# Two hybrid layers: the order of attention steps, gate pieces and branch mixing

**Profile.** One profiled execution on the slowest core, in us unless ns is written; L12 is line 12 of the kernel. 1 busy time (PEld: TensorE's weight loads), 2 busy tenths in 40 slices (PEclk: granted clock), 3 DMA queues, 4 the chain that ended last, 5 costly groups with the idle time before them and its releaser, 6 DMA issues.

```text
span 2636.0 us, 43744 instructions
## 1 busy us (share of the span) xinstructions
PE 2414.9 (92%) x18398; PEld 2290.4 (87%) x18398; DVE 1736.1 (66%) x2880; ACT 1222.8 (46%) x1909; POOL 359.0 (14%) x370
## 2 busy tenths in 40 slices
PE   2979989999889899999799999999899999897998
PEld 1968989998779799998699877999898999776998
DVE  4744877877557758776576667766777755564444
ACT  3443445545444455463544445544644534445443
POOL 1010121001001210010320111301101301102101
PEclk9988989999989999998799989999999999997999
DMA  6723876675436848774277523676542665321552
GB/s 278 264 96 114 295 262 221 252 279 207 177 128 222 292 174 303 272 258 149 96 287 279 201 96 112 242 286 240 210 174 96 239 210 175 112 96 65 194 190 81
DMA packets 74110, 522.32 MB, mean 198 GB/s; under 512 B 8214, under 2 KB 8250, under 8 KB 12730
## 3 DMA queue, kind: packets, MB, share of 16 engines
q1 hardware_dynamic: 73914, 519.53, 54.4%
HBM read 518.45 MB, written 1.05 MB: 197 GB/s over the span
## 4 chain that ended last, share of the span: by engine, by line
PE 78%; DVE 8%; DMA 6%; ACT 4%; POOL 2%; issue 1%; SPq 0%; POOLq 0%; DVEq 0%; ACTq 0%
PE banks_b L448 14%; PE banks_b L449 14%; PE banks_b L450 14%; PE banks_a L592 5%; PE banks_a L594 5%; PE banks_a L593 5%; DMA raw<-in_w_mg 4%; DVE w L1648 3%; PE banks_b L484 2%; PE banks_b L485 2%; PE banks_b L483 2%; PE banks_b L466 2%; PE banks_b L467 2%; PE banks_b L472 1%; PE banks_a L627 1%; ACT w L1135 1%
## 5 line engine op out<-in xcount | busy, mean ns | idle before, releaser
L1648 DVE TENSOR_TENSOR w<-raw,w 128x1024 fp32r<-128x1024 f32 (+1 forms) x716 | 832.6, 1206 | 369.4 <-ACT w L1135 369.0
L448 PE MATMUL banks_b<-h,w 128*128 128x256 f32 x3208 | 928.4, 289 | 27.8 <-POOL h L2341 19.3
L449 PE MATMUL banks_b<-h,w 128*128 128x256 f32 x3208 | 917.5, 286 | 0.0
L450 PE MATMUL banks_b<-h,w 128*128 128x256 f32 x3208 | 917.2, 286 | 0.0
L1135 ACT ACTIVATE w<-raw 128x1024 fp32r<-128x1024 f32 (+1 forms) x716 | 693.3, 1017 | 345.0 <-DMA raw<-in_w_mg 104.1
L448 PEld LDWEIGHTS banks_b<-h,w 128*128 128x128 f32 x3208 | 625.0, 195 | 35.8 <-issue 25.6
L449 PEld LDWEIGHTS banks_b<-h,w 128*128 128x128 f32 x3208 | 625.4, 195 | 3.6 <-issue 3.4
L450 PEld LDWEIGHTS banks_b<-h,w 128*128 128x128 f32 x3208 | 625.0, 195 | 0.0
L1665 DVE CUSTOM_DVE_ANT_0 raw<-raw,c_rows 128x1024 f32<-128x1024 f32 x288 | 380.7, 1358 | 49.0 <-DMA raw<-in_w_ada 22.6
L592 PE MATMUL banks_a<-y,w 128*128 128x256 f32 x1056 | 300.5, 285 | 1.0 <-DVE w L1648 1.0
L594 PE MATMUL banks_a<-y,w 128*128 128x256 f32 x1056 | 299.4, 284 | 0.0
(11 more groups left out here) (359 smaller groups left out, 3426.6 us busy)
## 6 DMA issues: line engine op xcount, KB each, us to landing
raw<-in_ada_w SPq DMA_DIRECT2D x96, 1024.0 KB, 5.0
raw<-in_ffn_in SPq DMA_DIRECT2D x88, 1024.0 KB, 5.0
raw<-in_w_ada SPq DMA_DIRECT2D x48, 1024.0 KB, 5.0
raw<-in_w_up SPq DMA_DIRECT2D x44, 1024.0 KB, 5.2
raw<-in_ffn_out SPq DMA_DIRECT2D x44, 1024.0 KB, 4.9
raw<-in_w_in SPq DMA_DIRECT2D x40, 1024.0 KB, 4.9
raw<-in_w_mg SPq DMA_DIRECT2D x24, 1024.0 KB, 5.3
raw<-in_w_down SPq DMA_DIRECT2D x22, 1024.0 KB, 4.9
```

Source lines behind the costliest of these rows:

```text
L448: pe.e.matmul(out, w[:, k, 0, c], act[:, k0 + k, 0, :], start=(k == 0), stop=False)
L449: pe.e.matmul(out, w[:, k, 0, c], act[:, k0 + k, 1, :], start=False, stop=False)
L450: m = pe.e.matmul(out, w[:, k, 1, c], act[:, k0 + k, 0, :], start=False, stop=(k == kts - 1))
L1648: dve.e.tensor_tensor(lo, raw, hi.bitcast(F32), ALU.subtract).then_inc(*up("dve_w_lo", t, z))
```

**Old kernel.**

| what | value |
|---|---|
| time, median of 3 runs | 2621.45 us (2621.14 to 2625.19) |
| profiled execution: its time, its span | 2637.82 us, 2636.0 us |
| TensorE matmul busy | 2414.9 us (92%) |
| VectorE busy | 1736.1 us (66%) |
| ScalarE busy | 1222.8 us (46%) |
| GpSimd busy | 359.0 us (14%) |
| chain that ended last | TensorE 78%, VectorE 8%, DMA 6%, ScalarE 4% |

**Reference program.**

```python
q = x_mod @ w_in            # split into the inputs of the three attentions
o_ret = head_group_norm(retention(rq, rk, rv)) * silu(rg)
o_gla = rms_norm(gla(gq, gk, gv, log_a)) * silu(gg)
o_fox = forgetting_attention(rms_norm(fq), rms_norm(fk), fv, f_logit)
mixed = sum(sigmoid(x_mod @ w_mg[n] + b_mg[n]) * (o[n] @ w_br[n]) for n in (0, 1, 2))
x = x + gate * (mixed @ w_o)        # then a convolutional feed-forward part
```

**Patch.** In `hybrid` of every engine's program the order is new. Second-attention pieces (`gk`, `gv`, `gq`) and the pieces of the output gates (`rg`, `gg`) come between the steps of the first two attentions, mostly one piece between two steps. The heads' norm is split into functions for mean, square, scale and gain, so that these can stand apart. The gate pieces of the first branch run inside the third attention; their result is kept as it is and gets its sigmoid later. The mixing goes branch by branch, a block of the third branch is rounded while the next is multiplied, and the mixing has five buffers in place of three.

```diff
         class Mix:
             c = Carve()
-            g = c.tile_sets(3, 2)
+            c.n = Hybrid.mix_at
+            g = c.tile_sets(5, 2)
# TensorE, hybrid: before rq, rk, rv, rg, nar, gq, gk, gv, ret steps, gla_gate, gg, gla steps, fq, fk, fv
+                narrow()
+                swap("rk", 1)
+                piece("rv", 0, 4, out("rv", 0), tm=True)
+                gla_gate()
+                ret_scores(0)
+                ret_scores(1)
+                piece("rv", 1, 5, out("rv", 1), tm=True)
+                ret_scores(2)
+                ret_scores(3)
+                ret_values(0)
+                ret_values(1)
+                project(("gk", l), "w_in", (l, 9), hk, ("dve_out", "gk", l), tm=True)
+                ret_values(2)
+                ret_values(3)
+                gla_decays()
+                piece("gv", 0, 10, out("gv", 0), tm=True)
+                for k in range(2):
+                    head_mean(("ret", l), q.o["ret"], k, lambda t: ("ret", l, t))
+                turn_decays(("fox", l), q.ff)
+                piece("gv", 1, 11, out("gv", 1), tm=True)
+                for k in range(2):
+                    head_square(("ret", l), k, 1, scratch)
+                cumulate(("fox", l), q.lf_tm)
+                project(("gq", l), "w_in", (l, 8), hk, ("act_out", "gq", l))
+                gla_states()
+                piece("rg", 0, 6, ("act_out", "rg", l, 0))
+                for hd in range(HEADS):
+                    gla_values(hd)
+                piece("rg", 1, 7, ("act_out", "rg", l, 1))
+                for k in range(2):
+                    head_square(("gla", l), k, 1, scratch)
+                piece("gg", 0, 12, ("act_out", "gg", l, 0))
+                piece("gg", 1, 13, ("act_out", "gg", l, 1))
+                piece("fq", 0, 14, out("fq", 0))
+                piece("fq", 1, 15, out("fq", 1))
+                fox_mean("fq", 0)
+                piece("fk", 0, 16, out("fk", 0))
+                fox_mean("fq", 1)
...
+                def mix_gate(n, c):
+                    project(("mg", l, c, n), "w_mg", (l, 4 * n + c), hk, ("act_out", "mg", l, c, n, 1))
+                def branch(n, c):
+                    take(("br", l, c, n), "w_br", (l, n, c), 4 * PC, 4)
+                    bank = claim(proj, "piece", "br", l, c, n)
+                    gemm_fm(("br", l, c, n), bank, y, ("branch", l), kts=4, k0=4 * n)
+                    bank.freed = [("dve_mixed", l, c, n)]
+                attend(("fox", l), 8, fox_scores, lambda i: i % 2 + 1, q.p, q.pt, fox_values, "act_out", lambda i: ("act_exp", "fox", l, i),
+                       {2 * c + 1: (lambda c=c: mix_gate(0, c)) for c in range(4)})
                 book.close("pe", ("mixer", l))
+                for n in (1, 2):
+                    for c in range(4):
+                        mix_gate(n, c)
+                        branch(n - 1, c)
                 for c in range(4):
-                    for n in range(3):
-                        project(("mg", l, c, n), "w_mg", (l, 4 * n + c), hk, ("act_out", "mg", l, c, n, 1))
-                        take(("br", l, c, n), "w_br", (l, n, c), 4 * PC, 4)
-                        ...
+                    branch(2, c)
# ScalarE, hybrid: the mixing
+                def mixed_out(c):
+                    for t in (2 * c, 2 * c + 1):
+                        act.wait_ge(*at("pool_step", "mix", l, c, 2))
+                        round_tile(h[:, t, 0, :], t1[:, t, :], "mixed", l, t)
...
                 for c in range(4):
+                    ahead("br", l, c, 2)
+                    if c:
+                        mixed_out(c - 1)
+                mixed_out(3)
# GpSimd, hybrid
+                for c in range(4):
+                    mix(1, c)
+                for c in range(4):
+                    mix(2, c)
+                    if c:
+                        rests(c - 1)
+                rests(3)
```

More of the change, by code:

```diff
@@ L333, in build, with gate @@
             c = Carve()
-            g = c.tile_sets(3, 2)
+            c.n = Hybrid.mix_at
+            g = c.tile_sets(5, 2)
+            def gate(n, c):
+                return Mix.g[(4 * n + c) % 5]
         class Ffn:
@@ L629, in means, with head_mean, head_square @@
                 return bank
[L631 to L637, removed]
+            def head_mean(tag, o, k, out_key):
+                for t in (2 * k, 2 * k + 1):
+                    pe.wait_ge(*at("act_out", *out_key(t)))
+                bank = means(tag, pair(o, k), k, "mean", 1, scratch)
+                bank.freed = [("dve_step", "head_center", *tag, k)]
+            def head_square(tag, k, width, ring):
                 pe.wait_ge(*at("act_square", *tag, k))
@@ L687, in out, with piece, swap, narrow @@
                     return ("dve_out", kind, l, j)
[L689 to L711, removed]
+                def piece(kind, j, n, freed, tm=False):
+                    project((kind, l, j), "w_in", (l, n), hk, freed, tm)
+                def swap(kind, j):
+                    swap_halves((kind, l, j), (q.qa if kind == "rq" else q.ka)[:, 2 * j:2 * j + 2, :], con("swap128"))
+                def narrow():
+                    take(("nar", l), "w_in_s", (l,), KT * P)
+                    bank = claim(proj, "piece", "nar", l)
+                    gemm_fm(("nar", l), bank, h, hk, n_tiles=1)
+                    bank.freed = [("act_out", "ff", l), ("dve_out", "low", l)]
                 def ret_scores(hd):
@@ L771, in hybrid, with gla_gate @@
-                for hd in range(HEADS):
+                def gla_gate():
+                    bank = claim(scratch, "gla_gate", l)
+                    pe.wait_ge(*at("dve_out", "low", l))
+                    pe.wait_ge(*landed(f"in_wa2{l}"))
+                    for z in range(TT):
+                        m = pe.e.matmul(bank.ap[:, z * 256:(z + 1) * 256], q.low[:, z * P:(z + 1) * P], wa2_sb[:, l * 256:(l + 1) * 256])
+                    m.then_inc(*up("pe_small", "gla_gate", l))
+                    bank.freed = [("dve_step", "log_f", "gla", l)]
@@ new lines, in gla_decays @@
+                def gla_decays():
+                    bank = claim(scratch, "gla_suffix", l)
+                    pe.wait_ge(*at("dve_step", "log_f", "gla", l))
+                    pe.e.matmul(bank.ap, con("gla_suffix"), q.la).then_inc(*up("pe_small", "gla_suffix", l))
+                    bank.freed = [("act_step", "gla_decay", l)]
+                    bank = claim(scratch, "gla_chunk", l)
+                    for hp in range(2):
+                        for z in range(TT):
+                            n = 4 * hp + 2 * z
+                            m = pe.e.matmul(bank.ap[:, n:n + 2], q.la[:, z * 256 + hp * P:z * 256 + hp * P + P], con("gla_chunk"))
+                    m.then_inc(*up("pe_small", "gla_chunk", l))
+                    bank.freed = [("act_step", "gla_chunk", l)]
@@ new lines, in gla_states @@
+                def gla_states():
+                    for n in range(4):
+                        r = slice(64 * (n % 2), 64 * (n % 2) + 64)
+                        bank = claim(scratch, "state", l, n)
+                        pe.wait_ge(*at("dve_step", "gla_key", l))
+                        pe.wait_ge(*at("dve_out", "gv", l, 1))
+                        for hp in range(2):
+                            for e in range(2):
+                                hd = 2 * hp + e
+                                m = pe.e.matmul(bank.ap[64 * e:64 * e + 64, hp * P:(hp + 1) * P], q.kb[r, n // 2, hd * 64:(hd + 1) * 64],
+                                                q.vb[r, n // 2, hd * P:(hd + 1) * P])
+                        m.then_inc(*up("pe_small", "state", l, n))
+                        bank.freed = [("dve_step", "state", l, n, 1)]
@@ L788, in hybrid, with fox_mean @@
-                for j in range(2):
-                    project(("fv", l, j), "w_in", (l, 18 + j), hk, out("fv", j), tm=True)
+                def fox_mean(kind, j):
+                    pe.wait_ge(*at("act_square", kind, l, j))
+                    bank = means((kind, l), flat(rope_tmp[j]), j, "square", 1, scratch)
+                    bank.freed = [("act_step", "head_ln", kind, l, j)]
+                piece("rq", 0, 0, ("act_out", "rq", l, 0))
+                pe.wait_ge(*landed("in_const1"))
@@ new lines, in hybrid @@
+                piece("rq", 1, 1, ("act_out", "rq", l, 1))
+                swap("rq", 0)
+                piece("rk", 0, 2, ("act_out", "rk", l, 0))
+                swap("rq", 1)
+                piece("rk", 1, 3, ("act_out", "rk", l, 1))
+                swap("rk", 0)
+                narrow()
[5 more added lines that the diff above has]
+                piece("rv", 1, 5, out("rv", 1), tm=True)
@@ new lines, in hybrid @@
+                for k in range(2):
[7 more added lines that the diff above has]
+                fox_mean("fq", 1)
+                piece("fk", 1, 17, out("fk", 1))
+                fox_mean("fk", 0)
@@ L791, in fox_scores @@
```

(211 more changed lines are left out.)

237 lines of the change are left out of this document (66 added, 171 removed).

**Estimate beforehand.** TensorE, bound in the attentions by idle time and a low clock, sets the path: about 25 of 29 us back plus 5 from the handover, 30 us a layer, 60 in two, from 2621 to about 2560 us, within 2536 to 2592.

**After the run.** Change in run time: -1.4%.

The changed kernel takes 2587.07 us (2585.86 to 2589.22), 36 us less than the kernel before beside it, 2623.14 us (2621.14 to 2625.19): the ratio is 0.9856 (0.9832 to 0.9879). Its profiled execution took 2586.35 us, with a span of 2584.6 us. That is the direction and the range that were forecast, but only 0.6 of the forecast 60 us, and the parts came out quite differently.

What follows compares the result with a forecast made beforehand.

Steps and rivals of the forecast that it cites:

- First two attentions: First two attentions of a hybrid layer: weight pieces between steps take back about 17 of 19.5 us lost to idle and clock.
- Third attention: Third attention of a hybrid layer: four gate pieces inside keep the clock up, taking back about 8 of 9.6 us lost.
- Handover to the output projection: End of the mixing: tile-by-tile mixing leaves two GpSimd rests, not four, behind the last branch, saving about 5 us a layer.
- The rival: VectorE's weight rests queue behind attention steps: 20 pieces each 2 us late, 40 us a layer, 2641 us; chance of slower 0.03.

**Why the prediction was right in direction and range, and wrong in its parts.**

The main cause of the measured outcome is the new order of the first two attentions. With that order alone the kernel took 2585.86 us (2576.65 to 2595.49), with the whole change 2587.07, and the kernel before 2623 to 2629 in three sets of runs. Pieces of weights fill the waits between the attentions' steps and keep the granted clock at 1.00. Up to the third attention's first score each layer is 26.4 us shorter. In the first layer, from 100 us to that score, the kernel before lost 26.0 us in its execution of 2623.85 us, 15.9 by idle time and 10.1 by the clock; the changed kernel loses nothing there.

**First two attentions: right mechanism, mis-sized term.** The forecast read a loss of 19.5 us in four stretches of 10 us and took back some 85% of it, about 17 us a layer. Measured: 26.4 us. All of the 19.5 us went, and so did 4.3 us of smaller losses in other stretches of the same trace, which the forecast did not count. The remaining 2 us are the difference between two traces of the kernel before, whose first score came at 227.0 us in one and at 229.2 in the other.

**Third attention: the wrong step.** The forecast counted 9.6 us lost at a clock of 0.54 and 0.50 and took back about 8 us a layer with gate pieces inside. That clock belonged to the first layer of one execution of 2637.8 us, 12 to 17 us longer than the three timed beside it. In the second layer of the same execution the scores ran at full clock, in 12.7 us and not 20.4, so taking both layers to be alike was wrong by the trace at hand; a second execution, of 2623.85 us, ran both layers at 1.00. Against that one the stretch from first score to last branch grew: 121.5 to 127.0 us in the first layer, 122.8 to 123.8 in the second. With the gate pieces put behind the attention and all else as changed, that stretch took 121.5 us where the clock held and 131.5 us where it fell to 0.50, and the kernel 2578.7 us at best and 2600.6 to 2603.4 us in four of five timed executions. So gate pieces inside cost 2.3 to 5.5 us a layer where the clock would have held without them, and bring 4.5 to 7.7 us where it would have fallen. The cost is that TensorE waits twice, 2.9 us, for the bank of a gate piece that ScalarE has yet to read out, and in one layer another 3.1 us because the clock fell all the same between the third gate piece and the fourth. What the gates inside buy is steadiness: 2585.9 to 2589.2 us. Put two steps later, they let that stretch grow to 128.4 us in both layers, with the clock fallen at its start.

**Handover to the output projection: wrong sign.** The forecast expected two rests behind the last branch and 5 us saved. Measured: 5.4 and 3.1 us more, from last branch to the next norm (39.1 to 44.5 and 40.8 to 43.9 us). The new mixing does it: with the old mixing behind the new order of attentions the stretch took 39.6 and 39.7 us. Third-branch pieces are half a piece long and no gate piece stands between them, while VectorE still makes its modulation steps and weight rests in order; the products that GpSimd waits for came at 334.96 and 338.90 us, when the last branch had ended at about 330 us. Two adds and six rests, not two rests, were still to do. Without modulation steps in this stretch it shrank to 35.7 and 36.7 us and the kernel to 2574.98 us. That is some 4 us a layer less than in the kernel before, but with steps moved to the feed-forward part, which the kernel before was not tried with.

**The rival** of the forecast, weight rests late by 2 us at each of 20 pieces, did not come about in the first two attentions, where TensorE is busy at full clock. The same queueing on VectorE did come about at the end of the mixing.

Per layer the forecast was 17 + 8 + 5 us saved; the three stretches measured 26.4 us saved, then 5.5 and 1.0 lost, then 5.4 and 3.1 lost. That the total fell into the range is in part luck: the term that was too small made up for part of the two that failed.

GpSimd's share in the handover shows in its durations: an add of 128x512 took 1.26 us where VectorE was idle (in the run without modulation steps) and 2.18 to 2.24 us beside VectorE's weight rests and modulation steps. The Trainium skill, page "SBUF — State Buffer", section "Who interferes with whom", says that a VectorE instruction with two SBUF inputs contends with a GpSimd instruction that reads SBUF, and that the port pair which they share is an exclusive lock. The traces agree: a modulation step, with two such inputs, that began at 327.58 us, before an add at 327.73, took 1.21 us, and the add 2.21; the next step began at 328.72 us, with that add still at work, and took 2.31 us.

**What to carry to other kernels.**

Putting independent weight pieces between dependent short steps is worth the loss that it fills, including the many small waits around the large ones; sum the whole stage, not its worst stretches. Before a low clock is counted as a gain, see whether the same stage of another layer and a second execution of the same kernel have it, and whether the profiled time agrees with the timed runs. A piece put between dependent steps also takes a bank, and the step behind it waits until that bank is read out. When work that filled a stage is moved out of it, look at what else is still paced by that stage's pieces: here half pieces without gates between them left VectorE's side work on the path.

**What the runs showed of the hardware.**

The same program, on the same work, can get either level of the granted clock in a stretch of short, dependent matmuls. In the first trace of the kernel before the third attention's scores ran at 0.54 and 0.50 in the first layer and at 1.00 in the second, in its second trace at 1.00; with the gate pieces behind, one execution had 1.00 in both layers and another 0.50 in the first and 1.00 in the second. With the new order of the first two attentions alone it was the second layer that fell. Stretched to half speed, the third attention costs 10 us a layer (131.5 against 121.4 us). The kernel with the gates behind had executions of 2578.7, 2586.6 and 2600.6 to 2603.4 us, at a mean clock of 0.965, 0.961 and 0.953 to 0.956. What decides it in an execution stays open. Full pieces between the steps kept the clock at 1.00 in the first two attentions; in the third, in the trace of the changed kernel, it fell in one layer of two between the third such piece and the fourth.
